# Feed-forward operands scaled by a partial norm and built beside the output product

## The edit

The output product takes the halves in the order 0, 1, 1, 0 and runs its first two units side by side over seven of the eight steps. The first four blocks of a half give a partial norm; it scales all blocks of that half, and sums and splits of the operands are placed between the units of the product. The full norm is summed as before; its ratio to the partial one is multiplied onto four results of every tile. The banks of two products are swapped in odd tiles, and the result buffers `pq`, `ha` and `hb` are single instead of double. The loads at the end of the tiles and in the down projection are ordered anew, and copies of the caches are issued earlier in the tiles and later in the down projection.

```diff
     def copies_due(self, p):
-        return COPIES[1] + (len(self.copies) - COPIES[1]) * (p + 1 - self.last) // DOWN
+        return COPIES[1] + (len(self.copies) - COPIES[1]) * max(0, p - 11 - self.last) // (DOWN - 12)
...
     def pe_third(self, ffn):
-        for i in range(2 * KD):
+        totals = {(5, 2): 0, (8, 5): 1, (15, 0): 2}
+        for i, k in [(i, k) for i in range(2) for k in range(KD - 1)] + [(0, KD - 1), (1, KD - 1)] + [
+                (i, k) for i in range(2, 2 * KD) for k in range(KD)]:
...
     def dve_third(self, ffn):
...
-            if i == 9:
-                ffn.dve_sums(0, 0, 4)
-            if i == 11:
-                add_squares(11)
-                ffn.dve_var(0)
+            if i == 5:
+                ffn.dve_var(0)
+                ffn.dve_inverse(0)
+            elif i == 6:
+                ffn.dve_scaled(0, 0, 4)
+            elif i == 7:
+                self.add_squares(7)
+                ffn.dve_sums(0, 0, 4)
+            elif i == 8:
+                ffn.dve_var(1)
+                ffn.dve_inverse(1)
+            elif i == 9:
+                ffn.dve_scaled(1, 0, 4)
+                ffn.dve_first_sums()
+            elif i == 10:
+                ffn.dve_scaled(3, 0, 2)
+                ffn.dve_next_sums(0, 2)
+            elif i == 11:
+                ffn.dve_scaled(3, 2, 3)
+                ffn.dve_next_sums(2, 3)
+                ffn.dve_low(5)
             elif i == 12:
-                ffn.dve_inverse(0)
-                ffn.dve_scaled(0)
+                ffn.dve_scaled(3, 3, 4)
+                ffn.dve_next_sums(3, 4)
+                ffn.dve_low(7)
             elif i == 13:
-                ffn.dve_scaled(1)
-                ffn.dve_low(0)
+                ffn.dve_scaled(2, 0, 1)
             elif i == 14:
-                ffn.dve_low(1)
-                ffn.dve_across()
-        add_squares(2 * KD - 1)
+                ffn.dve_scaled(2, 1, 2)
+                ffn.dve_low(2, 0, 2)
+                ffn.dve_var(2)
...
     def sequence(self, c):
-        return (1, 2, 5, 6, 7, 4, 3) if c == 0 else (1, 6, 7, 5, 2, 4, 3)
+        return {0: (1, 5, 7, 2, 6, 4, 3), 1: (1, 7, 2, 6, 5, 4, 3)}.get(c, (1, 6, 7, 5, 2, 4, 3))
...
+    def at(self, c, x):
+        return {1: 2 - c % 2 * 2, 2: 2 - c % 2 * 2, 6: c % 2 * 2, 7: 6, 4: 6, 5: 4, 3: 4}[x]
...
     def dve_operands(self):
...
+        self.dve_low(6)
+        self.dve_factor(1)
+        self.dve_scaled(2, 2, 4)
+        self.dve_low(2, 2, 4)
+        self.products.add_squares(15)
+        self.dve_last_sums()
+        self.dve_var(3)
+        self.dve_low(4)
...
+    def dve_scale(self, c, x, half, what):
+        dve = self.core.nc.vector
+        self.wait_sum(dve, c, what)
+        dve.tensor_tensor(x, x, self.factor(half), ALU.mult).then_inc(self.summed, 1)
+
+    def dve_gate(self, c):
+        dve = self.core.nc.vector
+        self.done(dve, c, 2)
+        if c:
+            dve.wait_ge(self.ha_out, 16 * c)
+        dve.tensor_tensor(half2(self.ha), self.bank(c, 1), half2(self.factor(0)), ALU.mult).then_inc(self.summed, 1)
...
+    def dve_tile(self, c):
+        more = c < TILES - 1
+        if more:
+            self.dve_sums(c + 1, 0, 2)
+        self.dve_last(c - 1)
+        self.dve_q(c)
+        if more:
+            self.dve_sums(c + 1, 2, 3)
+        self.dve_a(c)
+        self.dve_c22(c)
+        if more:
+            self.dve_sums(c + 1, 3, 4)
+        self.dve_scale(c, self.c2, 1, "c22")
+        self.dve_gate(c)
+        self.dve_c21(c)
+        self.dve_scale(c, self.cu, 0, "c21")
+        self.dve_ha(c)
+        self.dve_c12(c)
+        self.dve_scale(c, self.hb, 1, "c12")
...
     def sp_tile(self, c):
...
-        core.copy_until(COPIES[0] + (COPIES[1] - COPIES[0]) * (c + 1) // TILES)
+        core.copy_until(COPIES[0] + (COPIES[1] - COPIES[0]) * min(c + 1, TILES - 3) // (TILES - 3))
         if c == TILES - 1:
+            core.load_weights(core.last + 3)
+            for e in range(2):
+                self.load_h(e)
             core.load_weights(core.last + 5)
+            for e in range(2, 6):
+                self.load_h(e)
+            core.load_weights(core.last + 8)
         self.wait_sum(sp, c, "ha")
...
     def sp(self):
...
-        self.load_h(10)
-        self.load_h(11)
-        self.done(sp, TILES - 1, 4)
-        sp.wait_ge(core.a_lo, HELD)
-        for i in range(2):
-            sp.wait_ge(self.h_out[i], 32 * (TILES // 2))
+        for e in range(8, 12):
+            self.load_h(e)
         for k in range(KD):
             sp.dma_start(self.acc[:, k, :], core.x_mid[k]).then_inc(self.products.x_in[k // 2], 16)
         for n in range(len(self.chunks)):
             last = self.piece(n, 4) + len(self.chunks[n])
-            core.load_weights(last - RAW)
+            core.load_weights(min(last + 12, core.taken))
             if n + 2 < len(self.chunks):
                 for e in self.chunks[n + 2]:
                     self.load_h(e)
```

More of the change, by code:

```diff
@@ L2681, in squares_before, with saved @@
         return sum(1 for x in range(i) if x not in (0, 4))
+    def saved(self, eng, i):
+        eng.wait_ge(self.kept[i % 2], 16 * (i // 2 + 1))
     def pe_third(self, ffn):
         pe, core = self.core.nc.tensor, self.core
-        for i in range(2 * KD):
+        totals = {(5, 2): 0, (8, 5): 1, (15, 0): 2}
+        for i, k in [(i, k) for i in range(2) for k in range(KD - 1)] + [(0, KD - 1), (1, KD - 1)] + [
+                (i, k) for i in range(2, 2 * KD) for k in range(KD)]:
             g, half, m, u = self.third(i)
-            if i < 3:
-                pe.wait_ge(self.ev, 2 * KD)
-            else:
+            bank, p = 2 * (i % 3), self.p0[2] + g * KD
+            if k == 0 and i < 3:
+                pe.wait_ge(self.ev, 2 * KD - (i == 0))
+            elif k == 0:
@@ L2690, in pe_third @@
                 pe.wait_ge(self.oev, i - 2)
[L2691 to L2703, removed]
@@ L2704, in pe_third @@
-            if i % 8 < 7:
+            if i == 0:
+                pe.wait_ge(self.xl, self.first_row[2] + k + 1)
+            if i % KD == 0:
+                pe.wait_ge(core.w_lo, p + k + 1)
+            if (i, k) in totals:
+                self.total(totals[i, k], ffn)
+            hi, lo = core.operand(k)
+            last = across_half(core, bank, core.weight(p + k, slice(m * P, (m + 1) * P)),
+                               (hi[:, half * HT:(half + 1) * HT], lo[:, half * HT:(half + 1) * HT]), k == 0, k == KD - 1)
@@ L2705, in pe_third, with total @@
+            if i % 8 == 7:
+                last.then_inc(core.w_used, 1)
+            elif k == KD - 1:
                 last.then_inc(self.omm, 1)
-    def total(self, half):
+    def total(self, n, ffn):
         pe, core = self.core.nc.tensor, self.core
-        pe.wait_ge(self.sum, self.squares_before(2 * KD if half else 12))
+        half, bank = n % 2 if n < 2 else 3 - n, 6 if n < 3 else 0
+        pe.wait_ge(self.sum, self.squares_before(4 * n + 4))
+        if n in (1, 2):
+            pe.wait_ge(ffn.norm, 2 * n - 1)
+        elif n == 3:
+            pe.wait_ge(self.oev, 2 * KD)
@@ L2712, in total, with square @@
         for s in range(2):
             at = half * HT + s * Q
-            last = pe.matmul(core.ps[:, 6 + s, 0:Q], core.ones[:], self.ssq[:, at:at + Q], start=True, stop=True)
+            last = pe.matmul(core.ps[:, bank + s, 0:Q], core.ones[:], self.ssq[:, at:at + Q], start=True, stop=True)
         last.then_inc(self.tot, 1)
-    def act_third(self, ffn):
[L2720 to L2728, removed]
+    def square(self, i):
+        act = self.core.nc.scalar
+        g, half, m, u = self.third(i)
+        act.wait_ge(self.oev, i + 1)
+        if i in (0, 4):
+            out = self.ssq[:, half * HT:(half + 1) * HT]
+        else:
+            act.wait_ge(self.sum, self.squares_before(i))
+            out = self.spare[:, 0:HT]
+        act.activation(out, self.part(u, half), ACT.Square).then_inc(self.sqd, 1)
@@ L2730, in act_third, with add_squares @@
+    def add_squares(self, i):
+        dve = self.core.nc.vector
+        if i in (0, 4):
+            return
+        half = self.third(i)[1]
+        cols = slice(half * HT, (half + 1) * HT)
+        dve.wait_ge(self.sqd, i + 1)
+        dve.wait_ge(self.sum, self.squares_before(i))
+        dve.tensor_tensor(self.ssq[:, cols], self.ssq[:, cols], self.spare[:, 0:HT], ALU.add).then_inc(self.sum, 1)
+    def act_third(self, ffn):
+        act = self.core.nc.scalar
         act.wait_ge(self.prod, KD)
@@ L2732, in act_third @@
         for i in range(2 * KD):
-            square(i)
-            if i == 9:
+            if i == 15:
+                ffn.act_high(6, 0, 1)
+            self.square(i)
+            if i == 5:
+                ffn.act_root(0)
+            elif i == 6:
+                ffn.act_high(1)
+            elif i == 8:
+                ffn.act_root(1)
                 for x in MAKE:
                     ffn.act_round(0, x)
-            if i == 11:
```

(260 more changed lines are left out.)

133 lines of the change are left out of this document (55 added, 78 removed).

## The computation

```python
def _rmsnorm(x, g):
    xf = x.astype(jnp.float32)
    y = xf * lax.rsqrt(jnp.mean(xf * xf, axis=-1, keepdims=True) + NORM_EPS)
    return (y * g.astype(jnp.float32)).astype(x.dtype)

def _merge_and_ffn(x, o_att, h_m, om, ga, gb, w_att_out, w_m_out, w_o, norm2_g, w_gate, w_up, w_down):
    ...
    mixed = jax.nn.sigmoid(ga) * ya + jax.nn.sigmoid(gb) * yb
    x = x + jnp.einsum('btd,de->bte', mixed, w_o)
    h = _rmsnorm(x, norm2_g)
    ff = jax.nn.silu(jnp.einsum('btd,df->btf', h, w_gate)) * jnp.einsum('btd,df->btf', h, w_up)
    return x + jnp.einsum('btf,fd->btd', ff, w_down)
```

## Where the time went without the edit

| what | value |
|---|---|
| median of 3 runs | 2240.99 us (2239.17 to 2245.73) |
| profiled execution | 2246.47 us, span 2244.7 us |
| mean granted TensorE clock | 0.978 |
| TensorE (PE) busy | 2138.5 us, 95% |
| VectorE (DVE) busy | 997.3 us, 44% |
| ScalarE (ACT) busy | 630.4 us, 28% |
| GpSimd (POOL) busy | 697.0 us, 31% |

### One profiled run, no edit

The page is one execution under the profiler, slowest core; times in us unless marked ns, Lnnn a source line. Parts: engine busy times, 40 slices in busy tenths (PEclk is TensorE's granted clock), DMA queues, the critical chain, the costliest instruction groups (busy, mean ns, idle before and its releaser), DMA issues.

```text
span 2244.7 us, 35954 instructions
## 1 busy us (share of the span) xinstructions
PE 2138.5 (95%) x14240; PEld 1995.6 (89%) x14240; DVE 997.3 (44%) x2026; ACT 630.4 (28%) x1351; POOL 697.0 (31%) x632
## 2 busy tenths in 40 slices
PE   8999999999999999999999998959999999798799
PEld 6788899999877779999989998959999999798798
DVE  5575777674333322333475532683333333321122
ACT  5221455454333223333211110342232222201001
POOL 3422322132222312222335242124444444214240
PEclk9999999999999999999999999979999999898999
DMA  6634444255567635553685523224444344825542
GB/s 199 193 110 158 170 153 142 88 202 189 184 216 252 226 104 155 158 164 127 202 267 181 177 66 128 81 85 142 163 167 164 136 158 146 325 98 216 187 151 76
DMA packets 233734, 365.16 MB, mean 163 GB/s; under 512 B 39222, under 2 KB 134262, under 8 KB 230870
## 3 DMA queue, kind: packets, MB, share of 16 engines
q1 hardware_dynamic: 211534, 317.48, 42.6%
q10 hardware_dynamic: 22032, 45.38, 5.9%
HBM read 276.19 MB, written 174.68 MB: 201 GB/s over the span
## 4 chain that ended last, share of the span: by engine, by line
PE 53%; DVE 4%; DMA 3%; issue 1%; POOL 1%; ACT 1%; SPq 0%; DVEq 0%; POOLq 0%; ACTq 0%
PE ps L2800 23%; PE ps L2194 16%; PE ps L361 4%; PE ps L362 3%; PE ps L363 3%; DMA raw<-in_w_down 2%; PE ps L1632 1%; DMA h_mem<-c_ht 1%; POOL wlo L338 0%; PE ps L1407 0%; DVE x_c L2544 0%; PE ps L1624 0%; DVE x_a L2544 0%; PE ps L1615 0%; PE ps L1641 0%
## 5 line engine op out<-in xcount | busy, mean ns | idle before, releaser
L336 POOL CAST whi<-raw 128x512 fp32r<-128x512 f32 x228 | 167.7, 735 | 1113.4 <-PE ps L677 432.1
L338 POOL TENSOR_TENSOR wlo<-raw,whi 128x512 fp32r<-128x512 f32 x231 | 320.1, 1386 | 32.8 <-issue 8.7
L361 PE MATMUL ps<-whi,x_a 128*128 128x512 f32 x416 | 179.8, 432 | 0.0
L2800 PE MATMUL ps<-x_a,whi 128*128 128x258 f32 x960 | 160.1, 290 | 19.3 <-DVE x_a L3061 12.3
L362 PE MATMUL ps<-wlo,x_a 128*128 128x512 f32 x416 | 167.7, 403 | 0.0
L363 PE MATMUL ps<-whi,x_a 128*128 128x512 f32 x416 | 167.5, 403 | 0.0
L361 PE MATMUL ps<-whi,x_b 128*128 128x512 f32 x416 | 166.3, 400 | 0.0
L362 PE MATMUL ps<-wlo,x_b 128*128 128x512 f32 x416 | 166.0, 399 | 0.0
L363 PE MATMUL ps<-whi,x_b 128*128 128x512 f32 x416 | 165.9, 399 | 0.0
L2194 PE MATMUL ps<-x_a,whi 128*128 128x344 f32 x792 | 150.6, 326 | 14.2 <-issue 13.1
L731 ACT ACTIVATE zt<-ps 128x512 f32<-128x512 f32 x104 | 62.1, 597 | 360.2 <-PE ps L363 306.8
(11 more groups left out here) (406 smaller groups left out, 4824.2 us busy)
## 6 DMA issues: line engine op xcount, KB each, us to landing
out<-in_cache_kv_w SPq DMA_DIRECT2D x144, 512.0 KB, 6.1
raw<-in_w_in SPq DMA_DIRECT2D x147, 256.0 KB, 4.2
a_tr<-tt SPq DMA_DIRECT2D x48, 256.0 KB, 2.0
out<-in_cache_kv_w SPq DMA_DIRECT2D x24, 508.0 KB, 5.4
raw<-in_w_down SPq DMA_DIRECT2D x44, 256.0 KB, 5.4
gates<-e_sg ACTq DMA_DIRECT2D x16, 516.0 KB, 3.8
rw<-gates ACTq DMA_DIRECT2D x16, 516.0 KB, 4.9
out<-zt SPq DMA_DIRECT2D x26, 256.0 KB
```

The lines of the kernel that those rows point to most:

```text
L336: pool.tensor_copy(self.whi[:, self.place(p), :], raw).then_inc(self.w_hi, 1)
L338: pool.tensor_tensor(self.wlo[:, self.place(p), :], raw, self.whi[:, self.place(p), :].bitcast(F32), ALU.subtract).then_inc(self.w_lo, 1)
L361: nc.tensor.matmul(out, lhs[0], rhs[0], start=start, stop=False)
L2800: last = core.nc.tensor.matmul(core.ps[:, bank + s, 0:Q], a, b[:, s * Q:(s + 1) * Q], start=start and i == 0, stop=stop and i == 2, skip_g ...
```

## A guess before measuring

The prediction took TensorE to bound the kernel where the change acts, with room on VectorE. Its four terms, 7 + 24 + 10 + 27 = 68 us, led to 2172 us, range 2152 to 2198.

## Measured

Run time went down by 3.0%.

The changed kernel takes 2174.36 us (median of 4 runs, 2172.98 to 2176.42) against 2241.88 us before (2239.17 to 2245.73): a ratio of 0.9698, with a 95% interval of 0.9681 to 0.9716. It is 67.5 us faster. The profiled execution has a span of 2171.2 us, with a mean granted clock of 0.994.

The account below looks back on a forecast made before the run.

Parts of the forecast that it names:

- The down projection, 27 us forecast: Down projection: loading twelve pieces and more ahead removes two waits of 24.2 us together, with about 3 us slow clock.
- The first rows of the down projection, 10 us forecast: Before the down projection: rows loaded before the last tile's store cut a 15.3 us wait to about 5, 10 back.
- The output product, 7 us forecast: Output product: interleaving two units covers the 7.0 us wait for the last row of the sum, about 7 us.
- The operands of the first tile, 24 us forecast: Output product to second tile: a partial norm lets most operands be built beside the product, about 24 us back.
- The way to slower: Tiles: single buffers put multiplications on the path, 61 us; early operand work cancels its saving; about 2267 us, slower 0.03.

## Looking back

### Why the prediction was right, point by point

The change took 67.5 us off (2241.88 to 2174.36), and the forecast was 2172 us from a sum of 68 in four terms. That the sum fits so closely is partly luck: two terms missed by about 7 us in opposite directions. (2241 less 68 is 2173; the forecast has 2172.)

**The main cause.** Most of the gain is the order of the loads in the sync queue; the partial norm, the larger part of the code, is the smaller part of the time. The kernel before with nothing but the new order of loads and copies took 2193.6 us against 2240.6 (the median of nine runs of the kernel before, taken beside it), 47.0 us less. By its trace, 44.2 us of that lie in the wait ahead of the down projection and in the down projection; 3.2 lie in the first tile, where no load was moved, and their cause is open. The changed kernel with one line of it taken back, the weights loaded ahead in the down projection, took 2210.2 us: 35.8 us returned. Norm, operands and interleaving together make the remaining 19 us (2193.6 to 2174.4), of which the interleaving is 6.7. The trace of the kernel before shows how a queue that waits in order becomes a wait of TensorE. The sync queue (SPq; start, length, line, operation), then GpSimd, which splits the weights:

```profile
1972.29 0.52 SPq L313 DMA_DIRECT2D out<-in_cache_kv_w  x1
2016.18 0.80 SPq L3194 DMA_DIRECT2D rw<-h_ff  x2
...
2019.11 0.44 SPq L305 DMA_DIRECT2D raw<-in_w_down  x1
```

```profile
2027.21 0.61 POOL L336 CAST whi<-raw 128x512 fp32r<-128x512 f32 x1 [48.12 <-DMA raw<-in_w_down]
```

For 43 us the queue issues nothing, since its next entry, a load of a tile into rows that the current chunk still reads (L3194), waits for the end of that chunk. The weights of the next chunk stand behind it, are issued at 2019 us, reach GpSimd at 2027, and TensorE starts again at 2029, 13.1 us late. In the list of TensorE's waits "issue" stands as the releaser, which hid this; the queue's own waits show it (total, times, longest):

```profile
SPq L3194 <- PE ps L2194: 96.6, 2, 53.3
```

Windows in the kernel before, within the queue's wait and around its end, then around the same change of chunk in the one after (length, PE, PEld, DVE, ACT, POOL busy, granted clock, DMA share and GB/s):

```profile
1985.00:2016.00 31.00, 31.00 (x198) 30.86 (x196) 5.98 (x5) 0.00 (x0) 0.00 (x0) 1.00 0.00 1
...
2015.00:2037.00 22.00, 8.43 (x37) 7.89 (x36) 1.23 (x1) 6.05 (x6) 7.90 (x9) 0.69 0.89 350
```

```profile
1972.00:1984.00 12.00, 12.00 (x79) 12.00 (x78) 1.23 (x1) 0.00 (x0) 9.14 (x11) 1.00 0.89 318
```

From 1985 to 2016 us, before the wait, the DMA engines move next to nothing (a share of 0.00) while TensorE is busy throughout, so the transfers had room, and it was their place in the queue that held them back. After, the DMA engines are as busy at the change of chunk as before (0.89), but TensorE is not idle: the transfers now run beside a chunk whose weights are already split.

**The down projection, 27 us forecast: right mechanism, too small.** It measured 33.6 us (298.1 to 264.5). The forecast was that loading twelve pieces and more ahead removes two waits of 24.2 us, with about 3 us of slow clock. Both waits went. Left out were 3.7 us of short waits for freshly split weights behind them, and the slow clock was sized too small: the same 1656 matmuls of the down projection kept TensorE busy 265.2 us before and 259.4 after, 5.7 us less. 24.2, 3.7 and 5.7 make the 33.6.

**The first rows of the down projection, 10 us forecast: right.** Before, the load of the first row was issued at 1935.3 us, behind the store of the last tile's first half, and ScalarE waited 11.44 us for it. The wait of TensorE went from 15.3 to 5.4 us, and what stays is what was named: VectorE makes the low part of the first row (L3506) only behind the last gate product (L3250). VectorE in the changed kernel:

```profile
1902.04 0.98 DVE L3257 TENSOR_TENSOR acc<-acc,misc 128x516 f32<-128x516 f32 x1
1903.71 1.68 DVE L3250 TENSOR_TENSOR acc<-acc 128x516 f32<-128x516 f32 x1 [0.70 <-ACT acc L3243]
1905.31 2.36 DVE L3506 TENSOR_TENSOR rw<-rw 128x1032 fp32r<-128x1032 f32 x2
```

The first of the three is a multiplication by the true factor. In this last tile it stands in the way of TensorE; in the kernel with the new loads alone, which has no such multiplication, the wait is 3.8 us. How much of the 1.6 us between them it makes was not tried.

**The output product, 7 us forecast: right.** The forecast was that interleaving two units covers a wait of 7.0 us for the last row. The stage shortened by 7.7 us (106.8 to 99.1). With the first two units in order again, and all else as changed, the kernel took 2181.1 us, 6.7 us more, with a wait of 4.59 us for the eighth step; by its trace 5.5 us lie in this stage.

**The operands of the first tile, 24 us forecast: too much.** The forecast was that operands built beside the output product give back 24 of the 32 us that idle time and slow clock cost TensorE up to the second tile. The first tile itself did better than forecast, 52.8 to 25.0 us, so 27.8; some 5 us were left over the 20.2 of an undisturbed tile, where 8 were allowed. But the second tile took 31.0 instead of 20.2 us, which was not seen: 7.1 us of wait for a copy by ScalarE, 1.5 for weights that GpSimd splits, and 2.2 because its matmuls kept TensorE busy 22.45 us instead of 20.20, at a granted clock of 0.89 in the mean. Net it is 17.0 us. The step that failed was to call the multiplications by the true factor, with the reciprocals of 3.38 us ahead of them, off the path everywhere because VectorE has room. In tiles 3 to 22 they are: VectorE's busy time rose by 55.3 us and the twenty tiles took 404.3 against 405.2. In the first tile the true factor is not yet there. The two reciprocals and the multiplications stand in one chain on VectorE; ScalarE's second SiLU waits for its end, and in ScalarE's order the copy of the next tile's first product stands behind that SiLU. TensorE waited 7.1 us for the copy. With the copy ahead of both SiLU steps, and nothing else changed, the kernel took 2168.2 us, 6.2 us less than 2174.4, with 2.65 us of wait left for VectorE's own sum. That the reciprocals are the largest part of VectorE's chain is read from the trace; no run shortened them.

The reciprocals are long beside the rest of the chain: VectorE takes 3.38 us for 128 x 516 elements and 0.69 us for a multiplication of the same tile. The Trainium skill, page "VectorE: DVE Perf Modes", section "Walkthrough: the 8-slice pipeline in each mode", says that the reciprocal is made of repeated divide steps in the same pipeline as the simple operations; this trace agrees in so far as it takes 4.9 times as long.

**The way to slower did not come.** It held that single result buffers would put the four multiplications of every tile on the path, 61 us, and that the early operand work would delay the output product by as much as it saves. The twenty tiles at 404.3 us with TensorE busy 404.27 rule out the first, and the output product at 99.1 us against 106.8 the second.

### What to carry to other kernels

Where TensorE waits for "issue" or for freshly loaded weights, look at the queue that issues the loads: an entry that waits for buffers of the current step holds back every load behind it, and moving it may be worth more than a rewritten computation (here 35.8 us came back when one line was undone). Work that is off the path in the steady state can be on it in the first round, when its inputs are late and another engine's fixed order carries the delay over, and in the last, when the next stage waits for its result; sum these rounds separately. When several changes come together, put the cheap one alone into the old kernel: that tells what the expensive one adds.

### What the runs showed of the hardware

A wait of TensorE cost more than its length here. After the wait of 13.12 us in the down projection of the kernel before, the first six matmuls of 344 columns took 2.06 us together where they take 1.10 in the stretch before the wait, and the windows show granted clocks between the two levels of 1.2 and 2.4 GHz on average (0.69 over 22 us with the wait in it; 1.00 where TensorE has none). In the changed kernel with the first two units of the output product in order again, the same shows after a wait of only 4.59 us: 1.06 us for a group of four matmuls that takes 0.65. After the waits of 1.81, 1.65 and 1.46 us in the changed kernel such groups took 0.71 to 0.76 us, and the next ones 0.64 or 0.65 again.
